# Attention scores from one 256-column product per chunk, added afterwards

### Which function is being tuned?

```python
def sliding_window_attention_with_sinks(q, k, v, sinks):
    ...
    scores = jnp.einsum('bcqhgd,bckhd->bchgqk', qc, kc).astype(jnp.float32) * scale
    ...
    m = jnp.maximum(jnp.max(scores, axis=-1, keepdims=True), sink)
    p = jnp.exp(scores - m)
    probs = p / (jnp.sum(p, axis=-1, keepdims=True) + jnp.exp(sink - m))
    o = jnp.einsum('bchgqk,bckhd->bcqhgd', probs.astype(v.dtype), vc)
    return o.reshape(b, s, D_ATTN)

def reference(x, norm_pre, w_in, conv_w, sinks, w_proj_a, w_proj_b, w_out, norm_post):
    for i in range(DEPTH):
        h = rms_norm(x, norm_pre[i])
        proj = jnp.einsum('bsd,de->bse', h, w_in[i])
        xa, b_gate, c_gate, z_a, q, k, v, z_b, g_a, g_b = jnp.split(proj, SPLIT_POINTS, axis=-1)
        u_a = b_gate * causal_depthwise_conv(c_gate * xa, conv_w[i]) * jax.nn.silu(z_a)
        y_a = jnp.einsum('bsc,cd->bsd', u_a, w_proj_a[i])
        u_b = sliding_window_attention_with_sinks(q, k, v, sinks[i]) * jax.nn.silu(z_b)
        y_b = jnp.einsum('bsc,cd->bsd', u_b, w_proj_b[i])
        merged = jax.nn.sigmoid(g_a) * y_a + jax.nn.sigmoid(g_b) * y_b
        out = jnp.einsum('bsd,de->bse', merged, w_out[i])
        x = x + rms_norm(out, norm_post[i])
    return x
```

### Which lines change?

Each chunk's scores are made by one matmul instead of two: the moving operand holds the high and the low keys beside each other, 256 columns, and the two results lie side by side in banks 4 and 5. ScalarE copies the low half to the probs buffer, VectorE adds the high half to it there, and mask, maximum and exponential work on that buffer. Bank 5 is also that of the transposes, so the scores wait for the transposes issued before them to be drained (`ptlo_ready`), for pair 0 those of the values (`vlo_ready`), and the transposes wait for the scores before them to be added. Two transposes and the low part of the values come one job earlier.

```diff
 PAIR_STEPS = [tuple(j + n for n in (0, 1, 2, 3, 4, 6, 7)) for j in (10, 19, 28, 35)] + [
     tuple(JOB["q", 4] + n for n in steps) for steps in
-    ((2, 3, 4, 5, 6, 8, 9), (5, 6, 7, 8, 8, 10, 11), (8, 9, 10, 11, 11, 12, 13), (10, 11, 12, 13, 13, 14, 15))]
+    ((2, 3, 4, 5, 6, 7, 8), (5, 6, 7, 8, 8, 9, 10), (8, 9, 10, 11, 11, 12, 13), (10, 11, 12, 13, 13, 14, 15))]
+
+TURNS_BEFORE_SCORES = [sum(other[5] <= step[0] for other in PAIR_STEPS) for step in PAIR_STEPS]
+SCORES_BEFORE_TURN = [sum(other[0] < step[5] for other in PAIR_STEPS) for step in PAIR_STEPS]
...
-    scores_bank = bank[:, SCORE_BANK, :].rearrange("p (c n) -> p c n", n=P)
+
+    scores_banks = bank[:, SCORE_BANK:TURN_BANK + 1, :].rearrange("p b (c r n) -> p (b c) r n", r=2, n=P)
...
                 if s:
-                    pe.wait_ge(exp_done, s)
+                    pe.wait_ge(scores_added, s)
                 else:
                     pe.wait_ge(rstd2_ready, 1)
+                    pe.wait_ge(vlo_ready, 1)
+                if TURNS_BEFORE_SCORES[s]:
+                    pe.wait_ge(ptlo_ready, TURNS_BEFORE_SCORES[s])
                 for c in range(NC):
-                    for part in range(2):
-                        mm = nc.tensor.matmul(scores_bank[:, c, :], queries[:, s % 4, c, :],
-                                              keys[:, s % GROUPS, part, c * CHUNK:(c + 2) * CHUNK],
-                                              start=part == 0, stop=part == 1)
+                    mm = nc.tensor.matmul(scores_banks[:, c, :, :], queries[:, s % 4, c, :],
+                                          keys[:, s % GROUPS, :, c * CHUNK:(c + 2) * CHUNK], start=True, stop=True)
                 mm.then_inc(scores_done, 1)
...
                 if s:
                     pe.wait_ge(ptlo_ready, s)
-                else:
-                    pe.wait_ge(vlo_ready, 1)
+
+                pe.wait_ge(scores_added, SCORES_BEFORE_TURN[s])
...
+            def copy_low(s):
+
+                act.wait_ge(scores_done, s + 1)
+                if s >= 2:
+
+                    act.wait_ge(pT_done, s - 1)
+                A.activation(probs[:, s % 2, :, :], scores_banks[:, :, 1, :], ACT.Copy).then_inc(low_copied, 1)
+
             def exponentials(s):
 
                 act.wait_ge(negm_ready, s + 1)
-                if s >= 2:
-
-                    act.wait_ge(pT_done, s - 1)
                 for c in range(NC):
-                    A.activation(probs[:, s % 2, c, :], scores_bank[:, c, :], ACT.Exp, bias=negm[:, c:c + 1],
+                    A.activation(probs[:, s % 2, c, :], probs[:, s % 2, c, :], ACT.Exp, bias=negm[:, c:c + 1],
                                  scale=q_scale[:, c:c + 1], accum_out=esum[:, c:c + 1])
...
                 if j == NORM_JOB - 2:
                     x_norm()
+                if j in MAX_AT:
+                    copy_low(MAX_AT[j])
                 if j in EXP_AT:
                     exponentials(EXP_AT[j])
...
                 if step == 0:
 
-                    dve.wait_ge(scores_done, s + 1)
-                    V.tensor_scalar(scores_bank[:, 0, 0:CHUNK], scores_bank[:, 0, 0:CHUNK], halo_mask, None,
+                    dve.wait_ge(low_copied, s + 1)
+                    V.tensor_tensor(probs[:, s % 2, :, :], scores_banks[:, :, 0, :], probs[:, s % 2, :, :],
+                                    ALU.add).then_inc(scores_added, 1)
+                elif step == 1:
+                    dve.wait_ge(scores_added, s + 1)
+                    V.tensor_scalar(probs[:, s % 2, 0, 0:CHUNK], probs[:, s % 2, 0, 0:CHUNK], halo_mask, None,
                                     ALU.add).then_inc(masked, 1)
-                elif step == 1:
                     dve.wait_ge(masked, s + 1)
-                    V.tensor_reduce(mx[:, :], scores_bank, AX.X, ALU.max).then_inc(max_ready, 1)
+                    V.tensor_reduce(mx[:, :], probs[:, s % 2, :, :], AX.X, ALU.max).then_inc(max_ready, 1)
...
-                if j == TURN_V_AFTER + 5:
+                if j == TURN_V_AFTER + 4:
 
                     dve.wait_ge(vhi_ready, 1)
                     V.tensor_tensor(v_lo[:, :, :].rearrange("p c n -> p (c n)"), bank[:, TURN_BANK, :],
```

More of the change, by code:

```diff
@@ L250, in build_program @@
     uahi_ready, ualo_ready = sem("uahi_ready"), sem("ualo_ready")
-    scores_done, masked, max_ready, top_ready, negm_ready, exp_done = map(
-        sem, ("scores_done", "masked", "max_ready", "top_ready", "negm_ready", "exp_done"))
+    scores_done, low_copied, scores_added, masked, max_ready, top_ready, negm_ready, exp_done = map(
+        sem, ("scores_done", "low_copied", "scores_added", "masked", "max_ready", "top_ready", "negm_ready", "exp_done"))
     den_ready, rden_ready, probs_ready, pT_done, pthi_ready, ptlo_ready = map(
```

### What does the profiler show before the change?

How to read it: one execution, slowest core, us unless ns; L and a number is a source line. 1 busy time by engine, 2 the same in 40 slices (tenths; PEclk the granted TensorE clock), 3 DMA queues, 4 the chain that set the end, 5 groups by cost and what they waited for, 6 DMA issues and landing times.

```text
span 292.4 us, 5504 instructions; the slowest of 8 cores (289.9 to 292.4 us)
## 1 busy us (share of the span) xinstructions
PE 281.1 (96%) x1898; PEld 261.8 (90%) x1898; DVE 189.7 (65%) x266; ACT 161.0 (55%) x288; POOL 3.1 (1%) x12
## 2 busy tenths in 40 slices
PE   5799999999999999999999999999999999999991
PEld 5699999999999999999999988888888888888891
DVE  1573997977785669687675857565583664478242
ACT  3467966755474355558535785967553615526020
POOL 1001000000000000000000000000000000000000
PEclk9599999999999999999999999999999999999997
DMA  6999959764646526364534454364473549433021
GB/s 144 279 315 332 258 203 212 284 220 134 217 134 230 192 97 213 96 221 140 196 147 143 152 194 163 128 230 145 157 222 126 180 129 317 165 87 132 0 74 72
DMA packets 15370, 51.75 MB, mean 177 GB/s; under 512 B 1840, under 2 KB 2096, under 8 KB 15344
## 3 DMA queue, kind: packets, MB, share of 16 engines
q1 hardware_dynamic: 15200, 51.39, 54.4%
q10 hardware_dynamic: 144, 0.02, 0.1%
HBM read 50.35 MB, written 1.05 MB: 176 GB/s over the span
## 4 chain that ended last, share of the span: by engine, by line
PE 94%; DMA 3%; SPq 1%; DVE 1%; issue 0%; ACT 0%; DVEq 0%; POOLq 0%; ACTq 0%
PE bank L349 89%; DMA w_raw<-pieces 3%; PE bank L413 2%; PE bank L426 1%; PE bank L450 1%; SPq L322 0%; DVE x_rows L1009 0%; DVE w_lo L737 0%; DVEq L307 0%; ACT w_hi L547 0%; PE bank L458 0%; POOLq L307 0%; PE bank L399 0%; SPq L312 0%; PE bank L463 0%
## 5 line engine op out<-in xcount | busy, mean ns | idle before, releaser
L747 DVE TENSOR_TENSOR w_lo<-w_raw,w_hi 128x1024 fp32r<-128x1024 f32 x87 | 104.4, 1220 | 29.4 <-ACT w_hi L558 29.1
L349 PE MATMUL bank<-h_hi,w_hi 128*128 128x256 f32 (+2 forms) x400 | 115.3, 288 | 3.4 <-DVE w_lo L737 3.4
L349 PE MATMUL bank<-h_lo,w_hi 128*128 128x256 f32 (+2 forms) x400 | 114.5, 286 | 0.0
L349 PE MATMUL bank<-h_hi,w_lo 128*128 128x256 f32 (+2 forms) x400 | 114.4, 286 | 0.0
L558 ACT ACTIVATE w_hi<-w_raw 128x1024 fp32r<-128x1024 f32 x87 | 87.7, 1051 | 13.2 <-PE bank L349 10.7
L349 PEld LDWEIGHTS bank<-h_hi,w_hi 128*128 128x128 f32 x400 | 77.0, 193 | 3.9 <-issue 3.9
L349 PEld LDWEIGHTS bank<-h_hi,w_lo 128*128 128x128 f32 x400 | 77.2, 193 | 0.0
L349 PEld LDWEIGHTS bank<-h_lo,w_hi 128*128 128x128 f32 x400 | 77.1, 193 | 0.0
L349 PE MATMUL bank<-w_hi,ua_hi 128*128 128x512 f32 (+1 forms) x72 | 26.7, 370 | 0.0
L349 PE MATMUL bank<-w_hi,ua_lo 128*128 128x512 f32 (+1 forms) x72 | 26.4, 366 | 0.0
L349 PE MATMUL bank<-w_lo,ua_hi 128*128 128x512 f32 (+1 forms) x72 | 26.3, 366 | 0.0
(11 more groups left out here) (100 smaller groups left out, 284.7 us busy)
## 6 DMA issues: line engine op xcount, KB each, us to landing
w_raw<-pieces SPq DMA_DIRECT2D x87, 512.0 KB, 4.5
w_raw<-pieces SPq DMA_DIRECT2D x6, 256.0 KB, 9.2
x_rows<-x_own SPq DMA_DIRECT2D x2, 512.0 KB, 12.4
out<-x_rows SPq DMA_DIRECT2D x4, 256.0 KB, 2.3
stage<-x_turned SPq DMA_DIRECT2D x3, 320.0 KB, 8.5
gpost<-norm_post SPq DMA_DIRECT2D x1, 512.0 KB, 8.4
stage<-x_turned SPq DMA_DIRECT2D x2, 160.0 KB, 3.9
stage<-x_halo SPq DMA_DIRECT2D x1, 256.0 KB, 13.6
```

Source lines behind the costliest of these rows:

```text
L349: mm = nc.tensor.matmul(dst, s, v, start=first and n == 0, stop=last and n == 2)
L747: V.tensor_tensor(w_lo[:, p % RING, :], w_raw[:, p % RAW, :], f(w_hi[:, p % RING, :]), ALU.subtract).then_inc(wlo_ready, 1)
```

### How long did it take before?

| what | value |
|---|---|
| time, median of 3 runs (range) | 295.15 us (295.0 to 295.53) |
| span of the profiled execution, slowest core | 292.4 us |
| TensorE (PE) busy | 281.1 us, 96% |
| VectorE (DVE) busy | 189.7 us, 65% |
| ScalarE (ACT) busy | 161.0 us, 55% |
| chain that ended last, share of TensorE | 94% |
| TensorE's idle time before matmuls of jobs, until `w_lo` | 3.4 us, 2 times |
| VectorE subtraction for `w_lo`, mean of one | 1220 ns, 87 of them |
| ScalarE copy for `w_hi`, mean of one | 1051 ns, 87 of them |
| VectorE subtraction for `v_lo` | 681 ns |
| VectorE subtraction for `pt_lo`, mean of one | 687 ns |

### Did it help?

The edit cost 1.7% of the run time.

The changed kernel takes 300.17 us, against 294.88 us for the kernel before in the same runs: a ratio of 1.0172, 95% interval 1.0151 to 1.0194. It is 5.3 us slower by the medians.

What follows compares the result with a forecast made beforehand. TensorE was taken to bound the kernel, with 94% of the chain of waits, so savings and waits count in full: 2.9 us saved against 2.2 to 3.1 us lost gives 294.9 us, range 293.4 to 296.1 us.

Steps and rivals of the forecast that it cites:

- two waits of TensorE: At the scores of pair 0 and of the last pair, TensorE waits for bank readers: 1.1 us, and 1.1 to 1.7 us.
- The saving: Score products: four of about 256 columns replace eight of 128, 0.36 us saved a pair, 2.9 us over eight pairs.
- Copy and sum as work: Per pair a ScalarE copy and a VectorE sum, some 0.7 us each, hidden because these engines are 55% and 65% busy.
- Pair 0's wait for `v_lo`: Pair 0's scores: v_lo follows the gate product, done near 47.6, TensorE wants scores at 46.52; about 1.1 us lost.
- Pair 7's wait: Last pair's scores, after job 52, wait for pair 5's pt_lo, ready near 188.2: 1.1 us lost, up to 1.7.
- the sum of the losses: TensorE's waits over the whole kernel: 2.2 to 3.1 us lost, set against 2.9 us saved.
- some 0.3 us at pair 6: Pair 6's scores were to meet the pt_lo they wait for within some 0.3 us.
- the prediction's own sign of a slower outcome: Pair 6's wait opens by a microsecond and VectorE's delay reaches the weight splits: 296.2 us; chance of slower 0.18.

### Why was the prediction wrong?

**What was forecast.** 2.9 us saved by cheaper score products against 2.2 to 3.1 us lost in two waits of TensorE, hence no change that counts, 294.9 us. Measured: 300.17 us, 1.7% slower.

**The main cause.** The scores now share a bank with the transposes, so TensorE waits for those who read that bank (VectorE's subtractions for `v_lo` and `pt_lo`), and once for probabilities that a transpose moved one job earlier needs too soon. On a core whose clock didn't fall the five waits (pair 0's scores, pair 3's, pair 4's transposes, pair 6's scores, pair 7's) come to 1.2, 1.1, 0.95, 1.9 and 2.0 us beyond the usual pitch of the matmuls, 7.0 us in all, and the products right behind a wait start some 0.07 us slower each time, 0.3 us. Against that stand some 3.5 us that the cheaper products save by the starts of the jobs. What is left agrees with the 3.9 us that such a core loses between two fixed marks, the first transposes of the values and the last of the merge (232.9 us against 229.0). With the transposes in another bank, three steps moved back to their old place or behind `v_lo`, and the products, the copy and the sum all kept, the kernel had none of these five waits, took 226.2 us between the marks, and 291.93 us in all, 1.2% less than before.

**The saving: right in kind, its number in part by luck.** Four products of 256 columns instead of eight of 128 were to save 0.36 us a pair, 2.9 us. The kernel without the five waits saved 2.8 us between the marks on every core (226.2 against 229.0 us). By the starts of its jobs this is 0.4 us a pair and 0.65 us at pair 4, some 3.5 us in all, less 0.7 us lost to late weight subtractions. A product of 128 columns costs nearly as much as one of 256: 0.105 and 0.12 us from start to start.

**Copy and sum as work: right in the main.** They were to be hidden. VectorE and ScalarE have 5 us more each, and in the kernel without the five waits TensorE loses some 0.7 us, where VectorE's weight subtractions come too late for it (near 131 and 181 us). With the order and waits of the change alone, without copy, sum and wide products, it doesn't.

**Pair 0's wait for `v_lo`: right in size.** 1.1 us was forecast, 1.0 to 1.7 us of idle time came. Rows picked from the timelines of VectorE and TensorE of the kernel after, core 2, where it was longest (start us, duration us, idle before in brackets):

```profile
44.51 0.69 DVE L922 SCALAR_TENSOR_TENSOR gate_b<-gates 128x512 f32<-128x512 f32 x1 [0.88 <-ACT gates L654]
45.12 0.68 DVE L993 TENSOR_TENSOR v_lo<-bank,v_hi 128x512 fp32r<-128x512 f32 x1
45.95 0.71 PE L419 MATMUL bank<-keys,queries 128*128 128x256 f32 x4 [1.67 <-DVE v_lo L993]
```

`v_lo` stands right behind the gate product, as the timeline before let one see.

**Pair 7's wait: right in kind, a little above the upper end.** 1.1 to 1.7 us was forecast, and 1.8 us of idle time came, 2.0 us beyond the pitch. Rows of ScalarE, VectorE and TensorE, core 2:

```profile
185.75 0.57 ACT L593 ACTIVATE pt_hi<-bank 128x512 fp32r<-128x512 f32 x1
186.23 1.99 ACT L563 ACTIVATE w_hi<-w_raw 128x1024 fp32r<-128x1024 f32 x2
187.38 1.23 DVE L759 TENSOR_TENSOR w_lo<-w_raw,w_hi 128x1024 fp32r<-128x1024 f32 x1 [3.83 <-ACT w_hi L563]
188.52 0.68 DVE L795 TENSOR_TENSOR pt_lo<-bank,pt_hi 128x512 fp32r<-128x512 f32 x1
189.35 0.71 PE L419 MATMUL bank<-keys,queries 128*128 128x256 f32 x4 [1.81 <-DVE pt_lo L795]
```

The chain is the forecast one, link by link: `pt_hi`, a weight split of ScalarE, its partner on VectorE, `pt_lo`.

**The step that failed: the sum of the losses, with two waits missed and one mis-sized.** The prediction priced the waits of pair 0 and pair 7 and some 0.3 us at pair 6, 2.2 to 3.1 us; 7.0 us came. The two that it priced took 3.1 us of that, pair 6's scores 1.9 us, and two others had no term. Pair 3's scores were not looked at. They follow pair 2's transposes by one job, 2.9 us, which had no price as long as the two had banks of their own:

```profile
122.10 0.68 DVE L795 TENSOR_TENSOR pt_lo<-bank,pt_hi 128x512 fp32r<-128x512 f32 x1
122.93 0.71 PE L419 MATMUL bank<-keys,queries 128*128 128x256 f32 x4 [0.90 <-DVE pt_lo L795]
```

Pair 4's transposes, moved one job earlier, meet probabilities that aren't there (0.8 us of idle time). And pair 6's scores were to meet their `pt_lo` within 0.3 us; they waited 1.7 us. That this wait might open by a microsecond was the prediction's own sign of a slower outcome, at 296.2 us; it opened further, and the price had nothing for pairs 3 and 4 or for the clock:

```profile
166.00 1.27 ACT L585 ACTIVATE probs<-probs,rden 128x128 f32<-128x128 f32 x4
167.63 0.63 PE L431 MATMUL bank<-ident,probs 128*128 128x128 f32 x4 [0.80 <-ACT probs L585]
...
174.64 0.66 DVE L795 TENSOR_TENSOR pt_lo<-bank,pt_hi 128x512 fp32r<-128x512 f32 x1
175.45 0.71 PE L419 MATMUL bank<-keys,queries 128*128 128x256 f32 x4 [1.72 <-DVE pt_lo L795]
```

The prediction also set the saving and the waits side by side as if each counted in full. From pair 4 on they don't. With the order and waits alone in the kernel before, without copy, sum and wide products, pairs 0, 3 and 7 waited (1.3, 1.1 and 1.4 us, 299.17 us in all), and pairs 4 and 6 didn't. On two cores, one of each kernel, that reach the first mark at the same time, the `pt_lo` for which pair 6's scores wait ended at 177.6 us there and at 177.8 us in the changed kernel, while the changed kernel's TensorE was ready for these scores 1.9 us earlier. So what the cheaper products had gained until then went into longer waits: where the clock didn't fall, it was 233.0 to 233.2 us between the marks with the order alone and 232.9 us with the whole change. Whether `pt_lo` would have come earlier for the faster TensorE without copy and sum, no run shows.

The trace of the kernel before shows how far a reader can lag. The job that pair 5's scores follow ended near 162.0 us, and VectorE began to drain it at 164.5 us, after two weight subtractions (core 2):

```profile
162.04 1.01 PE L413 MATMUL bank<-keys,queries 128*128 128x128 f32 x8
...
164.52 0.69 DVE L852 TENSOR_TENSOR gates<-bank,rstd 128x512 f32<-128x512 f32 x1
```

This lag of 2.5 us cost nothing there, since TensorE went on into other banks. Where TensorE must wait for what stands behind such work in VectorE's order, it is paid.

**Not foreseen at all: the clock.** On three of the eight cores of the profiled execution TensorE's granted clock fell from 1.00 to 0.50 (2.4 to 1.2 GHz) behind the last wait, for 3 to 4 us, which cost 1.6 us there. The slowest core sets the time, and here it was one of these. A net 3.9 us of waits and 1.6 us of clock make 5.5 us on cores 0 and 4 between the marks, near the 5.3 us between the medians; how long each core's start took, which varies without the change, moves the rest. How often the clock falls in the executions that were not profiled isn't shown.

### What carries over to other kernels?

When results of two kinds move into one bank, every use of the one must wait for the last reader of the other, and what that costs is read at each place where they follow each other, not at the two that look worst: list all of them with the distance in TensorE's time and the reader's place in its engine's order. Read an engine's lag where it matters (when a job ended on TensorE, when its drain began), since the start of a drain isn't the end of the job. Time saved ahead of a wait whose end other engines set makes the wait longer and not the kernel shorter. A wait that looks too short to matter is paid twice if the clock falls behind it. Here the same wide products gave 1.2% once the transposes had a bank in which no score waits and three steps had moved; with the other bank alone the kernel still took 298.0 and 299.4 us, by waits at other places.

### What did the runs show of the hardware that was not expected?

The granted clock of TensorE fell from 1.00 to 0.50 (2.4 to 1.2 GHz) behind waits of under 2 us that other cores passed without it: after the last wait of 1.8 us, preceded 14 us earlier by one of 1.7 us, three of eight cores of the changed kernel fell and five did not. With the transposes in another bank and nothing else moved, seven of eight fell behind one wait of 3.0 us; with pair 0's steps and pair 4's transposes moved as well, all eight fell behind one of 4.8 us. The Trainium skill, "TensorE: Matmul & The Clock Gate", section "Part 1: The HAM clock gate (the "warmup" mystery)", gives the gate's idle and its busy state as 1.2 and 2.4 GHz and says that it is set by how busy the engine has recently been. The two levels agree with the 0.50 and 1.00 of the windows. Why three cores fell and five did not, no run here shows.
